# Differential attention: probabilities turned by VectorE squares and a scratch in DRAM instead of TensorE transposes

## What was changed

VectorE turns the 128x512 block of probabilities in squares of 32x32 (`dve.transpose`, step T of DVE). ACT stores the result to a scratch in DRAM (`store_turned`, 256 KB in rows of 2 KB), and reads it back with four transfers (`fetch_turned`), one to each group of 32 partitions, in rows of 512 bytes. Together these bring the keys onto the partitions. PE's transposes and ACT's copy from PSUM go. For the squares to fit, the keys are held in another order: the positions and both halves of k are written in `quarters`, and V reads the turned block in strides. The scratch has two buffers, the turned block in SBUF (`d_pt`) still one. `eb` of a block now waits until the store of the block before has landed, because both use `d_e[1]`. In the round k = 4 PE runs four parts (8 steps) where it ran one (2 steps) before V of block 2.

```diff
--- before.py
+++ after.py
@@ -2539,10 +2539,17 @@
         DP_ACT = steps("dist_act", " ".join(f"d{b}" for b in range(TB)) + " lexp")
         DP_PE = steps("dist_pe", "lam")
         dpos_loaded = sem("dpos_loaded")
-        DI_PE = steps("diff_pe", "rows sums vt0 vt1 inv0 inv1 " + dpiped("Sa{0} Sb{0}", "T{0}", "V{0}") + " osum oinv")
-        DI_ACT = steps("diff_act", "sq0 sq1 sq2 sq3 rows vt0 vt1 hq0 hq1 t0 hk0 hk1 t1 " + dpiped("ea{0} eb{0}", "pT{0}", "o{0}").replace(" o1", " o1 osq0") + " osq1")
+        d_turned = [nc.dram_tensor(f"diff_turned{n}", (P, SEQ), F32).ap() for n in range(2)]
+        d_stored = sem("diff_stored")
+        d_fetched = sem("diff_fetched")
+
+        def quarters(v):
+
+            return v.rearrange("p (q b i) -> p q b i", q=4, i=32)
+        DI_PE = steps("diff_pe", "rows sums vt0 vt1 inv0 inv1 " + dpiped("Sa{0} Sb{0}", "", "V{0}") + " osum oinv")
+        DI_ACT = steps("diff_act", "sq0 sq1 sq2 sq3 rows vt0 vt1 hq0 hq1 t0 hk0 hk1 t1 " + dpiped("ea{0} eb{0}", "", "o{0}").replace(" o1", " o1 osq0") + " osq1")
         DI_DVE = steps("diff_dve", "ms " + RSQRT + " nsl lq0 lq1 gate0 k0 k1 lk0 lk1 gate1 " +
-                       dpiped("sca{0} mxa{0} nba{0} scb{0} mxb{0} nbb{0}", "rec{0} rl{0} pb{0} p{0}", "", (1, 0)) +
+                       dpiped("sca{0} mxa{0} nba{0} scb{0} mxb{0} nbb{0}", "rec{0} rl{0} pb{0} p{0} T{0}", "", (1, 0)) +
                        " oadd0 oadd1 oms " + tagged("o_") + " og0 o0 og1 o1")
 
         OUT3 = OutStage("out3", 9, U_OUT3, T_OUT3, mix2_v, xh, xl)
@@ -2629,22 +2636,15 @@
                                  True, True).then_inc(DI_PE.mark(f"S{x}{k}"), 1)
                     yield 3
                 if 1 <= k <= TB:
-                    need(DI_DVE, f"p{k - 1}")
-                    if k >= 2:
-                        need(DI_ACT, f"pT{k - 2}")
-                    for c in range(TB):
-                        cs = slice(c * P, (c + 1) * P)
-                        mm = pe.transpose(work[2][:, cs], d_p[:, cs], ident)
-                    mm.then_inc(DI_PE.mark(f"T{k - 1}"), 1)
-                    yield 1
+                    yield 4 if k == TB else 1
                 if k >= 2:
-                    need(DI_ACT, f"pT{k - 2}")
+                    pe.wait_ge(d_fetched, 64 * (TB * p + k - 1))
                     if k >= 3:
                         need(DI_ACT, f"o{k - 3}")
                     for x in range(2):
                         for c in range(TB):
                             mm = pe.matmul(work[3][:, x * P:(x + 1) * P], d_vt[:, 256 * c + x * P:256 * c + (x + 1) * P],
-                                           d_pt[:, c * P:(c + 1) * P], start=(c == 0), stop=(c == TB - 1))
+                                           quarters(d_pt[:, :])[:, :, c], start=(c == 0), stop=(c == TB - 1))
                     mm.then_inc(DI_PE.mark(f"V{k - 2}"), 1)
                     yield 1
             yield 1
@@ -2656,7 +2656,10 @@
 
         def diff_act(act):
             pos = io["positions_2"]
-            act.dma_start(d_pos_i[:, :], pos.to_broadcast([P, SEQ])).then_inc(dpos_loaded, 16)
+            for q in range(4):
+                act.dma_start(quarters(d_pos_i[:, :])[:, q],
+                              pos.rearrange("a (b q i) -> (a q) b i", b=TB, q=4)[q:q + 1].to_broadcast([P, TB, 32]))\
+                   .then_inc(dpos_loaded, 16)
             act.dma_start(d_col_i[:, :], pos.rearrange("a (b t) -> t (a b)", t=P), allow_slow_non_contiguous=True)\
                .then_inc(dpos_loaded, 16)
             act.wait_ge(NB_PE.sem, NB_PE.done("rinv"))
@@ -2702,22 +2705,38 @@
                 act.activation(dk_hi[c][:, :], d_k[c][:, :], ACT.Copy).then_inc(DI_ACT.mark(f"hk{c}"), 1)
             before_scores()
             gate_tanh_of(1)
+
+            def store_turned(k):
+                need(DI_DVE, f"T{k}")
+                act.dma_start(d_turned[k % 2], d_e[1][:, :]).then_inc(d_stored, 16)
+
+            def fetch_turned(k):
+                if k:
+                    need(DI_PE, f"V{k - 1}")
+                by_keys = d_turned[k % 2].rearrange("(a i) (q x) -> q i a x", i=32, x=P)
+                for q in range(4):
+                    act.dma_start(tokens(d_pt[32 * q:32 * (q + 1), :], P), by_keys[q]).then_inc(d_fetched, 16)
+
             for k in dpipe:
+                if 1 <= k <= TB:
+                    store_turned(k - 1)
                 if k < TB:
                     for c, x in enumerate("ab"):
                         need(DI_DVE, f"nb{x}{k}")
                         if k:
-                            need(DI_DVE, f"p{k - 1}")
+                            if c == 0:
+                                need(DI_DVE, f"p{k - 1}")
+                            else:
+                                act.wait_ge(d_stored, 16 * (TB * p + k))
                         act.activation(d_e[c][:, :], d_sc[c][:, :], ACT.Exp, bias=d_row[:, 2 + c:3 + c],
                                        scale=d_small[:, 4 * c + k:4 * c + k + 1], accum_out=d_row[:, 4 + c:5 + c])\
                            .then_inc(DI_ACT.mark(f"e{x}{k}"), 1)
                 if 1 <= k < TB:
                     split(k)
                 if 1 <= k <= TB:
-                    need(DI_PE, f"T{k - 1}")
-                    if k >= 2:
-                        need(DI_PE, f"V{k - 2}")
-                    act.activation(d_pt[:, :], work[2][:, :], ACT.Copy).then_inc(DI_ACT.mark(f"pT{k - 1}"), 1)
+                    if k == TB:
+                        act.wait_ge(d_stored, 16 * (TB * p + k))
+                    fetch_turned(k - 1)
                 if k >= 2:
                     need(DI_PE, f"V{k - 2}")
                     act.activation(tokens(d_v[:, :], SEQ)[:, :, (k - 2) * P:(k - 1) * P], tokens(work[3][:, 0:256], P),
@@ -2740,7 +2759,7 @@
                  "qk")
             r = R2["subln"][0]
             done(dve.tensor_scalar(sub_gain[:, 0:2], par2[:, r:r + 2], 0.5 * (1.0 - LAM_INIT), None, ALU.mult), "sub")
-            dve.wait_ge(dpos_loaded, 32)
+            dve.wait_ge(dpos_loaded, 16 * 5)
             done(dve.tensor_copy(d_pos[:, :], d_pos_i[:, :]), "pos")
             chain()
             done(dve.tensor_scalar(d_pos_i[:, :], d_pos_i[:, :], 6, None, ALU.arith_shift_right), "chunk")
@@ -2779,7 +2798,11 @@
             def take(j, dst):
                 chain()
                 tile_done(dve, U_DIFF + 16 * p + 2 * j + 1)
-                dve.tensor_tensor(dst, proj[j % 4][:, :], d_r[:, :], ALU.mult).then_inc(tile_free, 1)
+                y, r = proj[j % 4][:, :], d_r[:, :]
+                if j in (2, 3):
+                    dst = quarters(dst)
+                    y, r = (v.rearrange("p (b q i) -> p q b i", b=TB, q=4) for v in (y, r))
+                dve.tensor_tensor(dst, y, r, ALU.mult).then_inc(tile_free, 1)
 
             def take_gate(x):
                 take(6 + x, d_gr[:, :])
@@ -2824,11 +2847,11 @@
                     done(dve.tensor_tensor(d_row[:, 8:9], d_row[:, 7:8], lam[:, 5:6], ALU.mult), f"rl{k - 1}")
                     chain()
                     done(dve.tensor_scalar(d_e[1][:, :], d_e[1][:, :], d_row[:, 8:9], None, ALU.mult), f"pb{k - 1}")
-                    if k >= 2:
-                        need(DI_PE, f"T{k - 2}")
                     chain()
                     done(dve.scalar_tensor_tensor(d_p[:, :], d_e[0][:, :], d_row[:, 6:7], d_e[1][:, :],
                                                   ALU.mult, ALU.subtract), f"p{k - 1}")
+                    chain()
+                    done(dve.transpose(d_e[1][:, :], d_p[:, :]), f"T{k - 1}")
                 if k < TB:
                     for c, x in enumerate("ab"):
                         need(DI_PE, f"S{x}{k}")
```

## The computation

```python
def diff_attend(q, k, v, pos, lam):       # q, k: 8 heads x 2 x 128; v: 8 heads x 256
    bias = -slope[h] * |pos_q - pos_k|
    sc = q . k * scale + bias             # for both halves c = 0, 1, keys masked by chunk
    p = softmax(sc)
    p_diff = p[:, 0] - lam * p[:, 1]      # 512 queries x 512 keys
    return p_diff @ v                     # then RMS norm per head and a gate
```

## Where the time went without the edit

| | |
|---|---|
| median of 3 runs | 3068.49 us (3065.79 to 3068.58) |
| the profiled execution: time, span | 3069.27 us, 3067.4 us |
| mean granted TensorE clock of that span | 0.997 |
| PE busy | 3027.1 us, 99% |
| POOL busy | 2072.4 us, 68% |
| DVE busy | 1555.2 us, 51% |
| ACT busy | 807.6 us, 26% |
| DMA | 239.57 MB, 78 GB/s mean |

### Its profile

How to read it: one execution, slowest core, us unless ns; L and a number is a source line. 1 busy time by engine, 2 the same in 40 slices (tenths; PEclk the granted TensorE clock), 3 DMA queues, 4 the chain that set the end, 5 groups by cost and what they waited for, 6 DMA issues and landing times.

```text
span 3067.4 us, 59713 instructions
## 1 busy us (share of the span) xinstructions
PE 3027.1 (99%) x19278; PEld 2484.5 (81%) x19278; DVE 1555.2 (51%) x3123; ACT 807.6 (26%) x1560; POOL 2072.4 (68%) x3468
## 2 busy tenths in 40 slices
PE   8999999999999999999999999999999999999999
PEld 6777777788888788788788878888888888888787
DVE  4666666666576735712577773154235334433600
ACT  2333333233232203200355552022112111211300
POOL 7565555588788685988733457897766766666575
PEclk9999999999999999999999999999999999999999
DMA  5222122132222232333211112332222222222142
GB/s 163 63 63 63 57 63 63 57 94 82 76 83 80 72 98 81 89 97 89 80 38 35 47 41 86 99 95 82 83 77 73 82 82 75 75 86 78 55 130 89
DMA packets 461251, 239.57 MB, mean 78 GB/s; under 512 B 27917, under 2 KB 456392, under 8 KB 461128
## 3 DMA queue, kind: packets, MB, share of 16 engines
q1 hardware_dynamic: 457148, 232.14, 26.0%
q10 hardware_dynamic: 3980, 5.63, 0.5%
HBM read 233.52 MB, written 4.19 MB: 77 GB/s over the span
## 4 chain that ended last, share of the span: by engine, by line
PE 90%; DVE 6%; issue 2%; ACT 1%; DMA 0%; DVEq 0%; SPq 0%; ACTq 0%; PEldq 0%
PE proj L349 25%; PE proj L351 24%; PE proj L350 24%; PE work L2646 2%; PE work L2222 2%; PE work L2215 1%; PE work L732 1%; PE work L351 1%; PE work L349 1%; PE work L350 1%; PE work L746 1%; PE work L1328 1%; PE work L1581 1%; PE work L804 1%; PE work L1567 1%
## 5 line engine op out<-in xcount | busy, mean ns | idle before, releaser
L321 POOL TENSOR_SCALAR w_hi<-raw_weights 128x256 fp32r<-128x256 f32 x1728 | 779.9, 460 | 962.1 <-DMA raw_weights<-w_in 315.2
L325 POOL TENSOR_TENSOR w_lo<-raw_weights,w_hi 128x256 fp32r<-128x256 f32 x1728 | 1356.7, 795 | 0.0
L349 PE MATMUL proj<-x_hi,w_hi 128*128 128x512 f32 x2976 | 1203.8, 404 | 6.7 <-DVE x_lo L1869 4.2
L351 PE MATMUL proj<-x_hi,w_lo 128*128 128x512 f32 x2976 | 1164.0, 391 | 0.0
L350 PE MATMUL proj<-x_lo,w_hi 128*128 128x512 f32 x2976 | 1161.4, 390 | 0.0
L349 PEld LDWEIGHTS proj<-x_hi,w_hi 128*128 128x128 f32 x2976 | 560.2, 188 | 134.8 <-issue 15.2
L351 PEld LDWEIGHTS proj<-x_hi,w_lo 128*128 128x128 f32 x2976 | 559.5, 188 | 121.3
L350 PEld LDWEIGHTS proj<-x_lo,w_hi 128*128 128x128 f32 x2976 | 561.2, 189 | 105.8 <-issue 2.2
L349 PE MATMUL proj<-o_hi,w_hi 128*128 128x512 f32 x253 | 100.2, 396 | 0.3 <-DVE o_lo L1454 0.3
L350 PE MATMUL proj<-o_lo,w_hi 128*128 128x512 f32 x253 | 98.7, 390 | 0.0
L351 PE MATMUL proj<-o_hi,w_lo 128*128 128x512 f32 x253 | 98.7, 390 | 0.0
(11 more groups left out here) (499 smaller groups left out, 3928.7 us busy)
## 6 DMA issues: line engine op xcount, KB each, us to landing
raw_weights<-w_in SPq DMA_DIRECT2D x260, 256.0 KB, 3.1
raw_weights<-b_w_in SPq DMA_DIRECT2D x256, 256.0 KB, 3.1
raw_weights<-a_w_in SPq DMA_DIRECT2D x100, 256.0 KB, 3.2
raw_weights<-w_out SPq DMA_DIRECT2D x64, 256.0 KB, 3.0
raw_weights<-a_w_out SPq DMA_DIRECT2D x64, 256.0 KB, 3.0
raw_weights<-b_w_out SPq DMA_DIRECT2D x64, 256.0 KB, 3.0
raw_weights<-a_w_kv_up SPq DMA_DIRECT2D x32, 256.0 KB, 2.8
mix<-x SPq DMA_DIRECT2D x4, 1024.0 KB, 8.9
```

The source lines that it names most:

```text
L321: pool.tensor_scalar(part(hi_v, s, q), part(raw_v, s, q), 1.0, 1.0, ALU.mult, ALU.mult).then_inc(hi_done, 1)
L325: pool.tensor_tensor(part(lo_v, s, q - 1), part(raw_v, s, q - 1), part(hi_v, s, q - 1).bitcast(F32), ALU.subtract).then_inc(w_split, 1)
L349: pe.matmul(out, w_h, a_h, start=start, stop=False)
L351: return pe.matmul(out, w_l, a_h, start=False, stop=stop)
```

## Timing with the edit

Slower: a run takes 0.96% more time than it did.

The changed kernel took 3097.43 us (median of 4 runs, 3096.41 to 3098.51) against 3067.8 us of the kernel before (4 runs). The ratio is 1.0096, with a 95% interval of 1.0084 to 1.0109: slower by 29.6 us. The forecast was 3101, slower, in the range 3080 to 3140. The profiled execution took 3096.41 us with a span of 3094.6, 27.2 more than before, at a mean granted clock of 0.992 against 0.997.

The account below looks back on a forecast made before the run. PE, 99% busy, was taken to bound the kernel. Seven heads at +2.9 (+20.3) and the last at +12.0 gave +32.3 on 3068.5: 3101 us, range 3080 to 3140.

Parts of the forecast that it names:

- PE saves 14.4: TensorE loses four transposes per block, 0.45 us for each of 32 blocks: 14.4 us, or 1.80 per head.
- VectorE, +0.5 at Sb of block 2: VectorE's added 0.78 us per block makes PE wait 0.4 at Sb of block 2, plus 0.1 restarting, per head.
- Store hidden, V of blocks 0 to 2 not held: Store lands 2.1 us after leaving, 1.8 to spare; V of block 0 counted 0.1 late, blocks 1 and 2 nothing.
- The last V, +2.4: Block 3's fetch waits for V of block 2 to release single-buffered `d_pt`; PE stands 2.4 us, bounds 2.0 and 4.1.
- The clock, +1.7 in each head: Behind the stand before each head's last V the granted clock falls to half, losing 1.7 us, bounds 0 and 3.4.
- A middle head +2.9: Each of seven heads: -1.80 + 0.5 + 0.1 + 2.4 + 1.7 = +2.9 us; seven give +20.3.
- The last head +12.0: Last head, +12.0 us: six added steps lengthen its chain 4.1, x_lo wait becomes 3.6, plus late V and clock falls.
- the last head with its low bounds: With every low bound and no clock fall, last head +7.9 and other heads +0.7 each: +13, 3081 us.
- the one with a covered fetch: Rival: block 3's fetch is covered, a head keeps -1.3; 3058 us, or 3065 with the moved steps counted; chance 0.05.

## Afterwards

### Why the prediction was right

- **PE saves 14.4.** Right: 14.0 with the transposes left out, 1.98 per head in seven heads and nothing in the last.
- **VectorE, +0.5 at Sb of block 2.** Right in place, 0.35 in size: Sb starts 1.03 behind Sa instead of 0.68. VectorE's transpose is 0.71 as its row elsewhere said. The wait is gone when one part of filler stands ahead.
- **Store hidden, V of blocks 0 to 2 not held.** Right; landing 2.0. Only in the last head did V of block 0 wait, 0.53, as the sum for that head had it.
- **The last V, +2.4.** 2.05, or 2.2 from V to V. V of block 3 starts 3.41 after the first issue, where 3.5 and 0.1 for waking were foreseen. The two parts of that were less exact: the landing time was 0.3 too long (2.1 for 2.4) and the issue 0.1 per transfer too short (0.45 apart for 0.35), and it is luck that they cancel. That the single buffer and the place of the six steps were the cause is shown twice, by a buffer and by a move of steps, each of which took the wait away.
- **The clock, +1.7 in each head.** Right in mechanism (nine useless products brought some 11 us back) and in size, 1.8. The reason given for a fall in every head, that every wait from 1.54 us on was followed by one, does not hold. In the same trace the clock stayed at 1.00 behind waits of 1.86 and 1.80 at the start (at 11.91 and 16.38). Of the 23 stands of 2.0 to 2.1 us in the three profiles that have them, 17 were followed by a fall. That six of seven heads had one in the profiled execution is close to the forecast in part by luck.
- **A middle head +2.9.** +2.5 with a fall, and without one +0.7 where the sum had 1.2: 15.7 for seven heads where the sum had 20.3. This is the term that was mis-sized most. The transposes gave 0.2 more, Sb and the last V cost 0.15 and 0.2 less, V of block 0 cost nothing, and one fall in seven was missing.
- **The last head +12.0.** 10.0 by the rows against the kernel before, 11.1 against the version with the last head turned by TensorE; the medians would give 16, but with an interval of at least 4 us on either side. The six steps counted in full, with the time of the clock 5.2 us by the rows; the first wait for x_lo was 2.69 rather than 3.6, the last 4.56.

The sum came out at 32.3 for 29.6, but the rows give 25.7, with both parts put too high. The rest of the 29.6 is 1.5 us from ahead of the stage and 2.4 from executions other than the profiled ones, which the sum knew nothing of. So the number is closer than the terms deserve. A slip in the bounds does not matter: the last head with its low bounds is 8.2 by the terms given, not 7.9. Of the rivals, the one with a covered fetch is what the second buffer and the moved steps each made: 3070.5 and 3068.7, where it had 3065 with the six steps counted.

### What to carry to other kernels

When work leaves the bottleneck engine for a path with transfers, look for the one place where the transfer can only start after the bottleneck engine's own last use of a buffer: there its whole latency is exposed, and cover that stands ahead of that use helps nothing. Put the filler between the release and the need, or give the last item another buffer. Count a stand of TensorE of about 2 us as up to twice its length for the clock behind it (here 1.8 us more in 17 of 23 cases), and give the last round of a loop its own sum, because its filler runs out.

### What the runs showed of the hardware

- TensorE's granted clock fell to half, at a cost of 1.8 us each time, behind 17 of 23 stands of 2.0 to 2.1 us: six of eight in the changed kernel, six of eight with the last head's steps moved back, five of seven with the last head by TensorE. The heads in which it held were not the same ones.
- The length of the one stand did not decide. The clock held behind 2.76 us in the version with the second buffer; behind 1.8 us at the end of the last head it fell in two of eight profiles; behind waits of 1.0 to 1.3 us before the last V it held seven times out of seven, but in another stage of the changed kernel it fell behind 1.22 us (at 1231.62, after 0.48 two microseconds before) and behind 1.32 (at 1250.16). What else decides stays open.
- Nine discarded products of 128x512 in the place of the stand, in each of eight heads, made the kernel 11 to 12 us faster.
- A fetch of 64 KB in four landed after 2.0 to 2.2 us, and after 3.9 us where it was issued together with two loads of 256 KB. That they meet is read from the trace of some heads; the loads were not moved, so the cause was not tried by itself.
- Four fetches of 32 partitions were issued 0.45 us apart; a store took 0.34 on the same queue, and constants left 0.35 apart.
